# Four instead of eight staging places for the projection's stores in a hybrid decoder step

## The edit

The number of staging places goes from 8 to 4. The three places that lay in a tensor of their own (`stg_more`) go, and of the five in the spare part of `wo` one goes, so that the weight buffers behind them move up by 176 columns. The waits follow `STG`: the copy of piece q waits for the store of piece q-4, and there are 4 store semaphores.

```diff
@@ -43,7 +43,7 @@
 NCH = 8
 CW = D_IN // NCH
 BANKS = 4
-STG = 8
+STG = 4
 TILES = NB + 1
 LCH = 16
 LW = D_IN // LCH
@@ -161,7 +161,6 @@
         idx8 = sb("idx8", [P, PH], U32)
         small = sb("small", [P, 168])
         mixTs = sb("mixTs", [P, KC * NS])
-        stg_more = sb("stg_more", [P, 3 * LW])
         proj, qsT = columns[:, 0:D_IN], columns[:, D_IN:]
@@ -227,13 +226,12 @@
         part = space(wof)
         xT_early = part(3 * D)
-        stg_wide = [stg_more[:, i * LW:(i + 1) * LW] for i in range(3)]
-        stg_early = [part(LW) for _ in range(STG - 3)] + stg_wide
+        stg_early = [part(LW) for _ in range(STG)]
         w_early = [part(KC * LW) for _ in range(3)]
         xT_first = w_early[2][:, 0:D]
         part = space(wof)
         xT_late = part(4 * D + KC * SPAD)
-        stg_late = [part(LW) for _ in range(STG - 3)] + stg_wide
+        stg_late = [part(LW) for _ in range(STG)]
         w_late = [part(KC * LW) for _ in range(2)]
```

## What the kernel has to compute

```python
xn = rms_norm(x, norm1_g)                       # 1024 prompt tokens + 8 sample tokens
qr, kr, vr, gr, qs, ks, vs = split(xn @ w_in)   # D_IN = 2816 columns, D_MODEL = 1024
h = x + concat([retention(qr, kr, vr, gr), window_attention(qs, ks, vs)]) @ w_out
# PEER: 8 heads, 16 of 16384 experts each, for every token
q = rms_norm(h, norm2_g) @ peer_w_q             # scores, two top-16s, idx and gates
a = gelu(einsum('thkd,td->thk', peer_u[idx], xt)) * gates
y = rms_norm(h + einsum('thk,thkd->td', a, peer_v[idx]), final_g)
```

## The kernel as it stood

| | |
|---|---|
| time, median of 3 runs | 3044.07 us (3042.38 to 3054.89) |
| the profiled execution's own time | 3054.89 us |
| its span, granted clock | 3053.1 us, 0.861 |
| TensorE matmul busy | 2245.6 us, 74% |
| VectorE busy | 2035.5 us, 67% |
| ScalarE busy | 1026.9 us, 34% |
| GpSimd busy | 1192.8 us, 39% |
| moved by DMA | 1213.93 MB, mean 398 GB/s |
| the chain that ended last | DMA 37%, PE 35%, DVE 14%, issue 6%, ACT 4%, POOL 3% |
| stores of the late pieces | first at 165.4 us, last at 1081.8 us |

### Its profile

The page is one execution under the profiler, slowest core; times in us unless marked ns, Lnnn a source line. Parts: engine busy times, 40 slices in busy tenths (PEclk is TensorE's granted clock), DMA queues, the critical chain, the costliest instruction groups (busy, mean ns, idle before and its releaser), DMA issues.

```text
span 3053.1 us, 29081 instructions
## 1 busy us (share of the span) xinstructions
PE 2245.6 (74%) x8810; PEld 960.8 (31%) x8810; DVE 2035.5 (67%) x4942; ACT 1026.9 (34%) x3215; POOL 1192.8 (39%) x1052
## 2 busy tenths in 40 slices
PE   8888969887698867866687576856785668678564
PEld 6556713553245532232222132212221122111111
DVE  2483547865578555787558865797568765886875
ACT  2222422334233343332433353233432343333222
POOL 0022334433443344434343444444444444444442
PEclk9999979998899989977798789978897789879777
DMA  8579999999999999989999999999999999999997
GB/s 327 196 302 383 383 420 406 419 399 402 419 418 412 405 405 420 406 361 392 420 421 416 402 421 421 421 403 421 421 416 408 414 421 420 405 409 422 416 421 312
DMA packets 194446, 1213.93 MB, mean 398 GB/s; under 512 B 25384, under 2 KB 44368, under 8 KB 60144
## 3 DMA queue, kind: packets, MB, share of 16 engines
q0 software_dynamic: 148608, 1082.20, 86.2%
q1 hardware_dynamic: 45680, 129.87, 11.0%
HBM read 1192.28 MB, written 20.23 MB: 397 GB/s over the span
## 4 chain that ended last, share of the span: by engine, by line
DMA 37%; PE 35%; DVE 14%; issue 6%; ACT 4%; POOL 3%; SPq 0%; POOLq 0%; DVEq 0%; ACTq 0%
DMA ring<-in_peer_uv,idxg 32%; PE ps L918 15%; PE ps L880 8%; DVE ring L1653 7%; PE ps L661 6%; POOL ring L586 3%; DMA columns<-proj_scratch 2%; ACT ring L982 2%; PE ps L861 1%; PE ps L634 1%; DVE columns L1507 1%; DVE columns L1558 1%; PE ps L678 1%; DVE columns L1500 1%; DVE columns L1564 1%
## 5 line engine op out<-in xcount | busy, mean ns | idle before, releaser
L586 POOL DMA_INDIRECT ring<-in_peer_uv,idxg x1024 | 1177.2, 1150 | 1641.9 <-PE ps L918 1401.7
L918 PE MATMUL ps<-ring 128*64 128x512 f32 x4096 | 1240.4, 737 | 695.0 <-ACT ring L982 694.8
L1653 DVE SCALAR_TENSOR_TENSOR ring<-ring,xlo 128x1024 f32<-128x1024 f32 x512 | 626.9, 1224 | 404.7 <-DMA ring<-in_peer_uv,idxg 394.2
L1653 DVE SCALAR_TENSOR_TENSOR ring<-ring,xhi 128x1024 f32<-128x1024 f32 x512 | 626.6, 1224 | 397.6 <-DMA ring<-in_peer_uv,idxg 388.2
L918 PEld LDWEIGHTS ps<-ring 128*64 128x64 f32 x4096 | 290.6, 158 | 1490.2 <-ACT ring L982 1027.1
L1163 ACT ACTIVATE small<-small 128x2 f32<-128x2 f32 x512 | 104.9, 205 | 1688.5 <-DVE ring L1653 1663.2
L661 PE MATMUL ps<-wo 128*128 128x176 f32 x1728 | 292.5, 326 | 36.5 <-issue 21.2
L982 ACT ACTIVATE ring<-gdiag,small 128x64 f32<-128x64 f32 x1024 | 302.0, 342 | 16.6
L661 PEld LDWEIGHTS ps<-wo 128*128 128x128 f32 x1728 | 268.9, 197 | 101.0 <-issue 81.4
L982 ACT ACTIVATE gdiag<-fold,gateg 128x64 f32<-128x64 f32 x1024 | 294.6, 335 | 1.5
L880 PE MATMUL ps<-keyw,work 128*128 128x512 f32 (+1 forms) x576 | 268.9, 611 | 1.1 <-ACT work L982 1.1
(11 more groups left out here) (201 smaller groups left out, 1560.4 us busy)
## 6 DMA issues: line engine op xcount, KB each, us to landing
wo<-in_w_in SPq DMA_DIRECT2D x44, 704.0 KB
ring<-in_peer_uv,idxg POOLq DMA_INDIRECT x1024
wo<-in_w_out SPq DMA_DIRECT2D x4, 4096.0 KB
columns<-proj_scratch SPq DMA_DIRECT2D x7, 1536.0 KB
ring<-in_w_in SPq DMA_DIRECT2D x7, 1408.0 KB, 7.7
ring<-in_wqT SPq DMA_DIRECT2D x16, 512.0 KB, 4.3
proj_scratch<-wo SPq DMA_DIRECT2D x70, 88.0 KB
h<-in_x_prompt SPq DMA_DIRECT2D x9, 512.0 KB, 8.4
```

Source lines behind the costliest of these rows:

```text
L586: nc.gpsimd.indirect_dma_start(row[r], None, A["peer_uv"], bass.IndirectOffsetOnAxis(ap=experts, axis=0)).then_inc(ld_row[r], 16)
L918: mm = nc.tensor.matmul(acc[side * HP:(side + 1) * HP, n * 512:(n + 1) * 512], row_u[r][:, 0:HP], row_v[r][:, n * 512:(n + 1) * 512], star ...
L1653: ins = stt(row_u[r], row_u[r], 1.0, (xlo, xhi)[unit % 2][:], ALU.mult, ALU.mult, accum_out=dot[:, r:r + 1])
```

## Expected

It took the DMA engines, nearly always busy from 165 to 1081 us, as the bound where the change acts. 3044 + 20 (tiles 2 and 3) + 20 (joints between chunks) = 3084 us, range 3045 to 3145 us.

## On the chip

The kernel now needs 0.54% more time.

With four places the kernel took 3061.26 us (median of 5 runs, 3057.47 to 3069.75), with eight 3044.33 us (5 runs, 3042.38 to 3054.89): 1.0054 times as long, with a 95% interval of 1.0032 to 1.0077. That is 17 us slower, where 40 us were forecast.

A forecast was written before the change was run, and what follows sets the result against it.

The forecast's parts named there:

- the stretch of tiles 2 and 3: 40 pieces up to 375 us: store landings of 14 to 21 us overrun copies 13.72 us apart; 20 us lost.
- 14 joints between weight chunks: From 520 us on: ScalarE stands about 8.6 us at each, gather buffers cover all but 1.5 us; 20 us lost.
- The first link: ScalarE's copy q needs the store of piece q-4 instead of q-8; a store takes 14 to 21 us to land.
- the joint that it had worked out: Copy at 542.27 us needs a store issued 5.4 us before, at 536.84 us; ScalarE stands about 8.6 us.
- The strongest other side: Rows in flight cover every stall, stores land in under 10 us, time stays 3044 us; chance of same 0.23.

## Review

### Why the direction was right and the size more than double

The prediction said slower by 40 us, from 3044 to 3084 us: 20 us in the stretch of tiles 2 and 3, and 20 us from 14 joints between weight chunks at 1.5 us each. The kernel became slower by 17 us.

**The main cause.** Four places make ScalarE wait for stores that are still on their way, 153 us in 34 waits. Most of that is free. The larger part of the loss (with four places for the 80 pieces from tile 4 on alone the kernel took 1.0048 times as long, some 15 us) comes from two moments, near 650 and 1020 us. There such a wait of 10.8 or 10.7 us holds a piece, the piece holds SyncE's wait for a weight buffer, and behind that wait stands the load of the next block's columns. The chain of the changed kernel shows it up to the issue of the columns, at 663.77 us:

```profile
635.98 15.12 DMA proj_scratch<-wo
...
651.12 0.42 ACT wo L980
...
651.58 5.02 PE ps L659 x16
...
662.09 0.33 SPq L379
...
663.77 0.75 SPq L462
664.57 17.60 DMA proj_scratch<-wo
682.19 0.42 ACT wo L980
```

From there the chain goes on by the store behind the columns and not by the columns, so it does not show by itself which of the two counts; VectorE and the runs with another order do. VectorE waits for the columns 12.8 and 13.3 us where it had waited 6.4 and 7.0 us, in front of the dots of the gathered rows, and the kernel falls back by 6.6 and 7.8 us there (by the start of VectorE's dot for each of the 1024 gathered rows, less the same start in the kernel before). When, still with four places, the picks (the chosen experts and their gates) and the columns were issued ahead of that weight chunk, near 643 us and not 664 us, the waits of ScalarE stayed (45.0 us from 500 to 720 us, against 44.2), and the two losses went down to 2.6 and 1.6 us against eight places in the same order. While VectorE stands, no gather buffer comes free, and the DMA engines run short of work. The windows of the traces show it (GB/s moved by DMA):

| window, us | eight places | four | four, columns earlier | eight, columns behind four stores |
|---|---|---|---|---|
| 240 to 380, tiles 1 to 3 | 380 | 359 | 371 | 380 |
| 540 to 640, joints alone | 402 | 404 | 405 | 404 |
| 640 to 720, first moment | 403 | 378 | 404 | 354 |
| 920 to 1010, joints alone | 403 | 403 | 400 | 407 |
| 1010 to 1100, second moment | 404 | 379 | 407 | 362 |

The granted clock does not tell the kernels apart: it was 0.859 both with four places and the columns earlier (span 3047.5 us) and with four places and the columns behind four stores (3068.8 us).

**The first link was right.** The prediction named the wait of a copy for the store four pieces back, and landings of 14 to 21 us among the gathers. In the stretch of tiles 2 and 3 stores in the chain took 14.0 to 19.9 us, later ones 11.3 to 17.8 us, and ScalarE did wait.

**The step that failed: a like price at every joint.** A joint is the moment between two weight chunks at which the stores that SyncE held leave together. The prediction let 1.5 us of each of 14 joints through to the gathers, 20 us in all. At the joint that it had worked out ScalarE waited 5.9 us, where 8.6 us were expected, and neither there nor at the other joints outside the two moments was anything lost: 0.1 us in the 96 rows ahead of the first, 0.3 us in the 112 rows between them. From 540 to 640 and from 920 to 1010 us ScalarE waited 33 us for stores in 12 waits, and the DMA engines moved as much as with eight places. Even the wait of 16.5 us that ends at 682 us, the longest near the first moment, ran beside VectorE's wait for the columns, which lasted until 679.6 us; with four places and the stores ahead of the columns it was 5.1 us, and the loss there grew to 12.0 us. That the 20 us for the joints came near the 15 us measured for the pieces from tile 4 on is luck: the 15 us came by a way that the sum does not have.

**What was not seen at all:** SyncE's order. The prediction looked at what a held SyncE does to the stores, not at what it does to the load behind them. With eight places that load already ended in a wait of VectorE (6.4 us), and what came on top had a direct price. The opposite test bears it out: with eight places, and so no wait for a store at all, issuing the columns behind four stores made VectorE wait 17.8 and 18.8 us, and the kernel took 3065.75 us, more than the change itself. The first microseconds were nearly free: with eight places and the columns earlier, both waits (6.4 and 7.0 us) were gone, and only 2.2 and 1.4 us came back at the two moments.

**The term that was mis-sized most: tiles 1 to 3.** The forecast for this stretch was 20 us, at 2 us for each four pieces, a price for which it had no row. With four places for these 48 pieces alone the kernel took 1.002 times as long (1.001 to 1.0029), so about 6 us. The waits were there, 63 us in 16 of them in that run. From row 16 to 48 the kernels with four early places fell back by 3.5 to 7.9 us against the kernel before (the changed kernel most), those with eight early places by -0.9 to 2.4 us. The way that the 6 us take is read from the chain and was not tested: three times between 229 and 307 us it runs from a store to the copy that waited for it and on to TensorE. TensorE has the least room in this stretch: from 300 to 380 us it is busy all 80 us with eight places and 75.15 us in the changed kernel, as these lines (the windows of the kernel before, then of the changed one) show; the DMA engines moved 359 instead of 380 GB/s from 240 to 380 us. (The 40 pieces of the forecast are the 32 of tiles 2 and 3 and the last eight of tile 1.)

```profile
300.00:380.00 80.00, 80.00 (x482) 60.40 (x482) 39.40 (x73) 39.51 (x112) 23.97 (x22) 1.00 0.99 385
```

```profile
300.00:380.00 80.00, 75.15 (x439) 57.48 (x440) 38.03 (x71) 37.22 (x104) 21.88 (x20) 0.98 0.93 350
```

**The strongest other side** said that rows in flight would cover every stall, stores would land in under 10 us, and the time stay at 3044 us. It was right of the joints, where the DMA engines did not run short although stores took more than 11 us, and missed the columns as well.

**What stays open.** Four places for the first 48 pieces alone and for the other 80 alone were timed at about 6 and 15 us (ratios 1.002 and 1.0048), which is 4 us over the 17 us of both together; the intervals allow that. With the columns early, four places still took 8.8 us more than eight, of which the early part is about 6 us; the rest lies within what these runs can tell. With the columns behind four stores the two differed by less than 2 us (3067.5 and 3065.75 us), so the early part is less certain than its ratio alone suggests.

### What to carry to other kernels

A wait on an engine has no price of its own: ask what stands behind it in the order of the engines that it holds, up to the queue that issues the next large load. Stalls of 4 to 8 us behind a ring of eight buffers were free here, and a stall of 11 us ahead of a load that VectorE already waited for cost about as much as it lengthened that wait. When a delay is hard to place, compare two traces unit by unit along the steady work, not by totals of waits: the steps show where the time goes, and how many places there are.

### What the runs showed of the hardware that was not expected

Four small stores ahead of a load hold it for longer than their bytes suggest. With eight places the 1.5 MB of columns ended VectorE's wait 17.0 us after their issue when they went right behind the picks (654.31 to 671.27 us), and 24.9 us after it when four stores of 88 KB, in rows of 704 bytes, went ahead of them (654.11 to 679.00 us): 8 us for 0.35 MB beside 1.5 MB. The second block shows the same, 17.6 us and 26.2 us. At the pace of the load itself, 1.5 MB in 17.0 us, 0.35 MB would take 4 us, an estimate. What in the stores holds the load was not tested. The Trainium skill, "DMA: Bandwidth & Descriptors", "Queues, rings and completion order", says that SyncE owns one row of queues, whose descriptors each DMA engine takes in order, while the engine goes round between the rows that have work. The traces here agree as far as they go: a store's landing grew with what SyncE had issued just ahead of it, 11.2 us behind a chunk, 15.1 us behind a chunk and the output, and 17.6 us behind a chunk and the columns, with the gathers going on beside it.
